# Prompt scores in two row halves: the 512-key chunks of an item's two maps issued in turn

## The chip, the core and the metric

The kernel runs on one core of a Trainium2 chip. The metric is the device time in microseconds (us) of one execution of the whole program. Engines are named as the profile names them: PE is TensorE's matmul, PEld its weight load, DVE is VectorE, ACT is ScalarE, POOL is GpSimd, SP is the queue that issues the transfers.

## What is computed

One inference step of a two-layer streaming encoder. Each layer normalizes its rows, projects them, runs two kinds of attention on prompt rows (1024 rows of one stream) and on sample rows (8 streams of 16 rows with 2048 cached keys each), and merges the two branches. The change touches the prompt's attention only. Cut to that:

```python
def diff_attn_block(q, k, v, q_pos, k_pos, lam):
    s = jnp.einsum('bqhmd,bkhmd->mbhqk', q, k).astype(jnp.float32) * (HEAD_DIM ** -0.5)
    mask = (k_pos[None, :] // CHUNK) <= (q_pos[:, None] // CHUNK)
    p = jax.nn.softmax(jnp.where(mask, s, NEG_INF), axis=-1)
    w = p[0] - lam * p[1]
    return jnp.einsum('bhqk,bkhe->bqhe', w.astype(v.dtype), v)

def sb_attn_block(q, k, v, q_pos, k_pos):
    z = jnp.einsum('bqhd,bkhd->bhqk', q, k).astype(jnp.float32) * (HEAD_DIM ** -0.5)
    mask = k_pos[None, :] < q_pos[:, None]
    log_fail = jnp.where(mask, jax.nn.log_sigmoid(-z), 0.0)
    after = lax.cumsum(log_fail, axis=3, reverse=True) - log_fail
    a = jnp.where(mask, jnp.exp(jax.nn.log_sigmoid(z) + after), 0.0)
    return jnp.einsum('bhqk,bkhd->bqhd', a.astype(v.dtype), v)
```

The first is differential attention: per head two maps of 64 dims (m = 0 and 1), each with its own softmax, whose difference weighs the values. The second is stick-breaking attention: 8 heads of 64 dims.

## The kernel before, in words

`build` runs two phases for each layer: `phase_mix` (projections, sample attention, prompt attention) and `phase_merge` (output projections). Within a phase every engine walks the same list of tokens, `PLAN`, made by `mix_plan`, and issues its own part of each token in that order. Each engine's program is in order; engines are tied by counting semaphores (`past(engine, name, value)` is a wait, `then_inc` an increment).

**The prompt's attention** is the list of steps of `attention_steps`, walked once for each of four head groups h = 1 to 4 in each layer, so eight times in all (called heads below). A head has 16 items n. Items 0 to 7 are differential attention: item n is the query block qb = n of 128 rows, its two maps are u = m = 0 and 1, and it sees (qb + 1) x 128 keys. Items 8 to 15 are stick-breaking: qb = n - 8, and the two "maps" are two heads of 64 dims. Both maps lie side by side in the same tiles: map 0 in partitions 0 to 63 and map 1 in partitions 64 to 127 of `qt_p` (queries) and `kt_p` (keys), both slices of A_kt. A score matmul thus uses 64 of the 128 rows of PE's array; the rows that a map uses are called its row half here. Map m's scores go to `sc[:, m, ...]`, two of the four banks of A_csc for each map. One matmul takes at most 512 keys (BLK), so items with more than 512 keys (qb 4 to 7) have two chunks for each map. The operands are f32, and one f32 matmul of the program stands in the trace as two MATMUL records (two passes), each with its weight load.

**The steps around the change**, for item n + 1 while item n is in work, in program order: "weights" of n on DVE; then for m = 0 and m = 1 "scores" (PE, line 514), for differential items "max" (DVE: a memset of the masked corner, line 808, and a minimum over the row, line 809), "functions" (ACT); then "values" of n - 1 (PE, line 535) and "out" (DVE, line 844 or 846), then the transposes "prob_t" of n (PE, line 490) with their copies (ACT line 658, DVE line 788). A few projection matmuls (line 569) are put between by the table `FILL`, nearly all of them in stick-breaking items.

- In differential items "functions" is one Exp per map (line 676, with the sum read behind it) that needs that map's minimum; its end releases that map's score banks (`p_s_free`). "weights" (lines 820, 821 and 823) needs both maps' Exp.
- In stick-breaking items "functions" is two Sigmoids per map (lines 682 and 683); the second releases the banks. A map's first Sigmoid waits until "weights" of the item before has used up that map's buffer. "weights" is a scan and a product per map (lines 835 and 836).

**The waits of "scores"** are line 511: map m of item n may start when "functions" of item n - 1 has released the banks of the same map m. Each map increments `p_qk_done` behind its own last chunk; "max" or "functions" of that map waits on that.

Of the kernel before, what the change touches and what calls it, by code (L numbers as in the profile page):

```python
# [15 lines left out]
P = 128  # L16
# [10 lines left out]
BLK = 512  # L27
# [53 lines left out]
ITEMS = 2 * NP_T  # L81
# [150 lines left out]
def phase_mix(nc, l, dram, const):  # L232
    scope, sbuf, psum = open_scope(nc, l)
    HD = HEAD_DIM
# [15 lines left out]
    with scope:  # L250
# [9 lines left out]
        S = {n: scope.enter_context(nc.semaphore(f"A{l}_{n}")) for n in names}  # L260
# [39 lines left out]
        qt_p, kt_p = slab(4), slab(5)  # L300
# [15 lines left out]
        sc = csc[:, :, :].rearrange("p (m k) c -> p m (k c)", m=2)  # L316
# [5 lines left out]
        def past(eng, name, value):  # L322

            if value > 0:
                eng.wait_ge(S[name], value)
# [10 lines left out]
        def copied(eng, h, r):  # L336

            for e in range(2):
                copied_one(eng, h, max(x for x in range(r + 1) if COPIER[x] == e))
# [5 lines left out]
        def samples_done(eng):  # L345

            eng.wait_ge(S["c_qk"], ITEMS_S)
            eng.wait_ge(S["c_free"], ITEMS_S)
            eng.wait_ge(S["round_free"], ROUNDS_S)
            eng.wait_ge(S["pv_done"], ITEMS_S * PVR)  # L350
            eng.wait_ge(S["c_o_ready"], ITEMS_S)
# [4 lines left out]
        with nc.Block() as block:  # L356
# [126 lines left out]
            def _(pe):  # L483
                def bank_free(h, r):

                    copied_one(pe, h, r - 2)

                def transpose_round(r, blocks):
                    for j, block_ in enumerate(blocks):
                        last = nc.tensor.transpose(turn[r % 2][:, j * P:(j + 1) * P], block_, ident[:, :])  # L490
                    last.then_inc(S["p_turned"], 1)

                def prompt(h, step):
                    kind, r = step[0], step[-1]
                    if kind == "slice_t":
                        _, a, which, half, r = step
                        if h == 1 and r == 0:
                            samples_done(pe)
                            pe.wait_ge(free[(TILES_ALONE - 1) % 2], (TILES_ALONE - 1) // 2 + 1)
                        bank_free(h, r)  # L500
                        if half == 0:
                            pe.wait_ge(S["p_nat_q" if which == 0 else "p_nat_k"], (h - 1) * 32 + 16 * (a + 1))
                        transpose_round(r, [nat[which][:, half * 4 + j, :] for j in range(4)])
                    elif kind == "scores":
                        _, n, m = step
                        a, qb = n // NP_T, n % NP_T
                        keys = (qb + 1) * P
                        if (qb, m) == (0, 0):
                            copied(pe, h, last_slice[a])

                        past(pe, "p_s_free", (h - 1) * (2 * ITEMS) + (2 * n + m - 1))
                        for c in range(0, keys, BLK):
                            e = min(keys, c + BLK)
                            last = nc.tensor.matmul(sc[:, m, c:e], qt_p[m * HD:(m + 1) * HD, qb * P:(qb + 1) * P],  # L514
                                                    kt_p[m * HD:(m + 1) * HD, c:e], start=True, stop=True)
                        last.then_inc(S["p_qk_done"], 1)
                    elif kind == "prob_t":
                        _, n, u, j, r = step
                        if j == 0:

                            pe.wait_ge(S["p_weights_ready"], (h - 1) * (2 * ITEMS) + (2 * n + (2 if n < NP_T else u + 1)))
                        bank_free(h, r)
                        transpose_round(r, [ew[n % 2][:, u, t * P:(t + 1) * P] for t in range(4 * j, min(4 * j + 4, n % NP_T + 1))])
                    elif kind == "values":
                        n = step[1]
                        a, qb = n // NP_T, n % NP_T
                        copied(pe, h, last_prob[n])

                        past(pe, "p_o_ready", (h - 1) * ITEMS + n)
                        if qb == 0:  # L530
                            pe.wait_ge(p_v_sems[a], h * 16)
                        for u in range(a + 1):
                            cols = slice(0, P) if a == 0 else slice(u * HD, (u + 1) * HD)
                            for j in range(qb + 1):
                                last = nc.tensor.matmul(ov[:, cols], wt[:, u, j * P:(j + 1) * P], nat_v[a][:, j, cols],  # L535
                                                        start=(j == 0), stop=(j == qb))
                        last.then_inc(S["p_pv_done"], 1)

                pe.wait_ge(const["loaded"], 16 * const["n_loads"])
                for token in PLAN:  # L540
                    kind, n = token[0], token[1]
                    if kind == "ht":
# [3 lines left out]
                        for half in range(2):  # L546
                            for k in range(HALF):
                                last = nc.tensor.transpose(csc[:, n % 2 * 2 + half, k * P:(k + 1) * P],
                                                           hn[:, (half * HALF + k) * P:(half * HALF + k + 1) * P], ident[:, :])
                            last.then_inc(S["ht_tr"], 1)  # L550
                    elif kind == "mm":
# [14 lines left out]
                        for kk in range(2):  # L566
                            k, cols = 2 * p + kk, slice(kk * BLK, (kk + 1) * BLK)
                            for j, (h, w) in enumerate(((ht_hi, w_hi), (ht_hi, w_lo), (ht_lo, w_hi))):
                                last = nc.tensor.matmul(acc[:, acc_bank(n), :], h[:, k, rows], w[:, slot, cols],  # L569
                                                        start=(k == 0 and j == 0), stop=(k == KC - 1 and j == 2))  # L570
# [4 lines left out]
                    elif kind == "scores":  # L575
# [7 lines left out]
                        for d in range(4):  # L583
                            for b in range(4):
                                for c in range(NC):
                                    o = (c * 4 + d) * 32
                                    quad = slice(32 * b, 32 * b + 32)
                                    last = nc.tensor.matmul(csc[32 * c:32 * c + 32, b, :], qkt[quad, 0, o:o + 32], kt[quad, :, o:o + 32],  # L588
                                                            start=(d == 0), stop=(d == 3))
                        last.then_inc(S["c_qk"], 1)  # L590
                    elif kind == "new_scores":
# [3 lines left out]
                        for d in range(4):  # L595
                            for c in range(NC):
                                o = (c * 4 + d) * 32
                                last = nc.tensor.matmul(tr[32 * c:32 * c + 32, 0:DEC_SEQ], qkt[0:32, 0, o:o + 32], qkt[0:32, 1, o:o + DEC_SEQ],
                                                        start=(d == 0), stop=(d == 3))
                        last.then_inc(S["turned"], 1)  # L600
                    elif kind == "prob_t":
# [4 lines left out]
                        if token[2] == 0:  # L606
                            last = nc.tensor.transpose(tr[0:DEC_SEQ, 0:P], probs[:, PAST_LEN:KEYS], ident[:, :])
                        else:
                            for j in range(PIECE):
                                o = ((token[2] - 1) * PIECE + j) * P  # L610
                                last = nc.tensor.transpose(tr[:, j * P:(j + 1) * P], probs[:, o:o + P], ident[:, :])  # L611
                        last.then_inc(S["turned"], 1)
                    elif kind == "values":
                        r = token[2]
                        pe.wait_ge(S["round_free"], ROUND["prob_t", n, r] + 1)
                        if r == 0:
                            pe.wait_ge(S["vn_in"], 16 * (n + 1))
                            if n:
                                pe.wait_ge(S["c_o_ready"], n)
                            for c in range(NC):  # L620
                                last = nc.tensor.matmul(ov[32 * c:32 * c + 32, 0:P], pt_new[:, 32 * c:32 * c + 32],
                                                        v_new[:, c * P:(c + 1) * P], start=True, stop=False)
                        else:
                            slot = (r - 1) % 2
                            pe.wait_ge(v_sems[slot], 16 * (2 * n + (r - 1) // 2 + 1))
                            for j in range(PIECE):
                                for c in range(NC):
                                    last = nc.tensor.matmul(ov[32 * c:32 * c + 32, 0:P], pt[:, slot, j, 32 * c:32 * c + 32],  # L628
                                                            v_in[:, slot, j, c * P:(c + 1) * P], start=False,
                                                            stop=(r == PVR - 1 and j == PIECE - 1))  # L630
                        last.then_inc(S["pv_done"], 1)
                    elif kind == "select":
                        pe.wait_ge(S["osc_ready"], n + 1)
                        nc.tensor.matmul(ov[0:HD, P:2 * P], pair_sum[:, :], osc[:, :], start=True, stop=True).then_inc(S["sel_done"], 1)
                    elif kind == "prompt":
                        prompt(n, token[2])
# [801 lines left out]
```

## Time and profile before

| | |
|---|---|
| time, median of 3 runs | 3037.23 us (3032.76 to 3044.52) |
| the profiled execution's own time | 3028.33 us |
| its span in the trace | 3026.5 us |
| PE busy | 2687.6 us, 89% of the span |
| DVE busy | 1594.0 us, 53% |
| ACT busy | 891.5 us, 29% |
| mean granted TensorE clock | 0.948 |

Heads lie at 837 to 1244 us (layer 0) and 2349 to 2767 us (layer 1) of the span. A busy PE includes matmuls that run side by side, and an engine's idle time matters only where something else waits for it: in the prompt's attention PE, DVE and ACT pass each item round a ring, so the reading goes item by item. The program's line numbers are those of the kernel before.

### The profile page before, as it was taken

The page shows a single profiled execution, that of the slowest core. Times are in us where ns is not written, and L with a number is a line of the kernel's source. Part 1 is how long each engine was busy: PE and PEld are TensorE (multiplying, and loading weights), DVE is VectorE, ACT ScalarE, POOL GpSimd, SP SyncE. Part 2 cuts the span into 40 slices and gives each one's busy share as a digit, 9 for nine tenths or more (in the row PEclk, how much of TensorE's full clock was granted, in tenths as well). Part 3 has the DMA queues.
Part 4 walks back from the last instruction along what each step waited for, and adds up shares of the span by engine and source line. Part 5 has one row for each costly group of instructions (what it writes and reads, how often), then busy time and mean ns, then how long its engine had stood idle before and what let it go on. Part 6 is the DMA issues. An engine that isn't in the chain of part 4 may idle for free. (4 is left out here: it accounts for less than half of the span.)

```text
span 3026.5 us, 50396 instructions
## 1 busy us (share of the span) xinstructions
PE 2687.6 (89%) x21040; PEld 2050.4 (68%) x21040; DVE 1594.0 (53%) x2127; ACT 891.5 (29%) x1537; POOL 101.0 (3%) x260
## 2 busy tenths in 40 slices
PE   6978999889998998789969789998899988997898
PEld 5755767667766766668857567666677666665687
DVE  5634444453366676565356344444533766766653
ACT  4112222222244454320031222222222444543211
POOL 0000000000010110100000000000000101100000
PEclk9989999999999999889979899999999999998899
DMA  5267787667621211254252778866676211114432
GB/s 209 92 259 261 290 297 252 224 241 238 218 64 48 61 43 39 96 179 139 83 208 90 258 269 302 290 248 221 241 251 205 63 55 55 43 40 148 146 133 83
DMA packets 263610, 505.85 MB, mean 167 GB/s; under 512 B 39904, under 2 KB 110688, under 8 KB 247008
## 3 DMA queue, kind: packets, MB, share of 16 engines
q1 hardware_dynamic: 263392, 502.73, 48.0%
q8 instruction: 163, 2.67, 0.4%
q14 instruction: 55, 0.45, 0.1%
HBM read 427.14 MB, written 75.50 MB: 166 GB/s over the span
## 5 line engine op out<-in xcount | busy, mean ns | idle before, releaser
L569 PE MATMUL A_acc<-A_w_hi,A_ht_hi 128*128 128x512 f32 x1728 | 730.8, 423 | 22.3 <-DVE A_ht_lo L900 14.3
L569 PE MATMUL A_acc<-A_w_lo,A_ht_hi 128*128 128x512 f32 x1728 | 687.2, 398 | 0.0
L569 PE MATMUL A_acc<-A_w_hi,A_ht_lo 128*128 128x512 f32 x1728 | 687.0, 398 | 0.0
L569 PEld LDWEIGHTS A_acc<-A_w_hi,A_ht_hi 128*128 128x128 f32 x1728 | 334.0, 193 | 113.2 <-issue 22.5
L569 PEld LDWEIGHTS A_acc<-A_w_hi,A_ht_lo 128*128 128x128 f32 x1728 | 332.0, 192 | 75.4
L569 PEld LDWEIGHTS A_acc<-A_w_lo,A_ht_hi 128*128 128x128 f32 x1728 | 334.6, 194 | 56.5
L919 DVE STREAM_TRANSPOSE A_kt<-A_kt 128x2048 f32<-128x2048 f32 x128 | 293.5, 2303 | 94.7 <-DMA A_kt<-in_cache_da_k 70.5
L535 PEld LDWEIGHTS A_ov<-A_kt,A_probs 128*128 128x128 f32 x1728 | 214.6, 200 | 71.9 <-issue 48.7
L535 PE MATMUL A_ov<-A_kt,A_probs 128*128 128x64 f32 (+1 forms) x1728 | 235.1, 290 | 10.0 <-ACT A_probs L658 7.8
L514 PE MATMUL A_csc<-A_kt 64*128 64x512 f32 (+3 forms) x768 | 216.7, 563 | 23.3 <-ACT A_v L676 23.3
L904 DVE TENSOR_TENSOR A_w_lo<-A_w_raw,A_w_hi 128x1024 fp32r<-128x1024 f32 x96 | 116.1, 1218 | 221.1 <-ACT A_w_hi L714 220.9
L722 ACT ACTIVATE A_stage<-A_acc 128x512 f32<-128x512 f32 x180 | 107.4, 597 | 358.7 <-PE A_acc L569 226.5
L628 PE MATMUL A_ov<-A_v,A_pt 128*32 128x128 f32 x4096 | 142.6, 280 | 47.2 <-ACT A_pt L764 28.4
L714 ACT ACTIVATE A_w_hi<-A_w_raw 128x1024 fp32r<-128x1024 f32 x96 | 100.8, 1058 | 249.4 <-DMA A_w_raw<-in_w_in 135.1
L835 DVE TENSOR_TENSOR_SCAN A_fail<-A_kt 128x255 f32<-128x255 f32 (+7 forms) x128 | 172.4, 1347 | 0.3 <-issue 0.3
L764 ACT ACTIVATE A_pt<-A_tr 128x512 f32<-128x512 f32 x128 | 76.2, 595 | 311.3 <-PE A_tr L611 311.3
L628 PEld LDWEIGHTS A_ov<-A_v,A_pt 128*32 128x32 f32 x4096 | 106.4, 111 | 90.0 <-issue 53.6
L514 PEld LDWEIGHTS A_csc<-A_kt 64*128 64x128 f32 x768 | 98.2, 201 | 99.9 <-issue 57.3
L588 PE MATMUL A_csc<-A_kt,A_qkt 32*32 32x512 f32 x4096 | 142.8, 597 | 0.0
L676 ACT ACTIVATE A_v<-A_csc,B_stats 128x256 f32<-128x256 f32 (+7 forms) x128 | 94.8, 741 | 138.8 <-DVE B_stats L809 134.8
L772 POOL TENSOR_SCALAR_AFFINE_SELECT A_kt<-A_kt 128x128 f32<-128x128 f32 x128 | 46.9, 366 | 2629.0 <-ACT A_kt L682 2628.5
L682 ACT ACTIVATE A_kt<-A_csc 128x256 f32<-128x256 f32 (+7 forms) x128 | 83.5, 652 | 164.5 <-DVE A_v L836 144.7
(134 smaller groups left out, 3270.7 us busy)
## 6 DMA issues: line engine op xcount, KB each, us to landing
A_kt<-in_cache_da_k SPq DMA_DIRECT2D x64, 1024.0 KB, 10.5
A_v<-in_cache_da_v SPq DMA_DIRECT2D x64, 1024.0 KB, 5.8
A_kt<-in_cache_sb_k SPq DMA_DIRECT2D x64, 1024.0 KB, 12.1
A_v<-in_cache_sb_v SPq DMA_DIRECT2D x64, 1024.0 KB, 5.6
A_w_raw<-in_w_in SPq DMA_DIRECT2D x96, 512.0 KB, 4.4
tmp_gates<-A_stage SPq DMA_DIRECT2D x72, 256.0 KB, 2.4
D_gate<-tmp_gates SPq DMA_DIRECT2D x72, 256.0 KB, 3.5
D_w_raw<-in_w_merge SPq DMA_DIRECT2D x32, 512.0 KB, 5.7
```

Source lines behind the costliest of these rows:

```text
L514: last = nc.tensor.matmul(sc[:, m, c:e], qt_p[m * HD:(m + 1) * HD, qb * P:(qb + 1) * P], kt_p[m * HD:(m + 1) * HD, c:e], start=True, stop= ...
L535: last = nc.tensor.matmul(ov[:, cols], wt[:, u, j * P:(j + 1) * P], nat_v[a][:, j, cols], start=(j == 0), stop=(j == qb))
L569: last = nc.tensor.matmul(acc[:, acc_bank(n), :], h[:, k, rows], w[:, slot, cols], start=(k == 0 and j == 0), stop=(k == KC - 1 and j == 2))
L588: last = nc.tensor.matmul(csc[32 * c:32 * c + 32, b, :], qkt[quad, 0, o:o + 32], kt[quad, :, o:o + 32], start=(d == 0), stop=(d == 3))
L628: last = nc.tensor.matmul(ov[32 * c:32 * c + 32, 0:P], pt[:, slot, j, 32 * c:32 * c + 32], v_in[:, slot, j, c * P:(c + 1) * P], start=Fals ...
L676: nc.scalar.activation(e, z, ACT.Exp, scale=-1.0, bias=stats[n % 2][:, m:m + 1], accum_out=stats[n % 2][:, 2 + m:3 + m]).then_inc(S["p_s_f ...
L682: nc.scalar.activation(fun[:, m, 0:keys], z, ACT.Sigmoid).then_inc(S["p_raw_ready"], 1)
L714: nc.scalar.activation(w_hi[:, n % WSLOTS, :], w_raw[:, n % 2, :], ACT.Copy).then_inc(S["w_hi_done"], 1)
L722: ins = nc.scalar.activation(stage[:, n % 2, :], acc[:, acc_bank(n), :], ACT.Sigmoid if gate else ACT.Copy)
L835: step_(nc.vector.tensor_tensor_scan(out_, in_, in_, 1.0, ALU.mult, ALU.bypass))
L904: nc.vector.tensor_tensor(w_lo[:, n % WSLOTS, :], w_raw[:, n % 2, :], w_hi[:, n % WSLOTS, :].bitcast(F32), ALU.subtract).then_inc(S["w_lo_ ...
L919: nc.vector.transpose(keys, keys).then_inc(S["key_turned"], 1)
```

## The change

In the score step the loop over maps moves inside the loop over 512-key chunks, and both maps are issued at the step of map 0. One wait stands ahead of both maps in place of one for each: it is for the release that map 1 waited for before. Each map still increments `p_qk_done` behind its own last chunk. The step of map 1 issues nothing on PE. The programs of DVE, ACT, POOL and SP have the same instructions and waits in the same order.

```diff
-                        past(pe, "p_s_free", (h - 1) * (2 * ITEMS) + (2 * n + m - 1))
-                        for c in range(0, keys, BLK):
-                            e = min(keys, c + BLK)
-                            last = nc.tensor.matmul(sc[:, m, c:e], qt_p[m * HD:(m + 1) * HD, qb * P:(qb + 1) * P],
-                                                    kt_p[m * HD:(m + 1) * HD, c:e], start=True, stop=True)
-                        last.then_inc(S["p_qk_done"], 1)
+                        if m == 0:
+                            past(pe, "p_s_free", (h - 1) * (2 * ITEMS) + 2 * n)
+                            for c in range(0, keys, BLK):
+                                e = min(keys, c + BLK)
+                                for u in range(2):
+                                    last = nc.tensor.matmul(sc[:, u, c:e], qt_p[u * HD:(u + 1) * HD, qb * P:(qb + 1) * P],
+                                                            kt_p[u * HD:(u + 1) * HD, c:e], start=True, stop=True)
+                                    if e == keys:
+                                        last.then_inc(S["p_qk_done"], 1)
```

PE at differential item 6 of layer 0's first head (896 keys: a chunk of 512 and one of 384), before. A_csc<-A_kt are the scores, A_ov the values of item 4, A_tr and A_acc the transposes of item 5:

```order
2662 L490 MATMUL A_tr<-ident,A_v 128x128 [waits A0_p_f_a,A0_p_weights_ready]
2663 L490 MATMUL A_tr<-ident,A_v 128x128 x3
2664 L490 MATMUL A_acc<-ident,A_v 128x128 [waits A0_p_f_v]
2665 L514 MATMUL A_csc<-A_kt 128x512 [waits A0_p_s_free]
2666 L514 MATMUL A_csc<-A_kt 128x384
2667 L514 MATMUL A_csc<-A_kt 128x512 [waits A0_p_s_free]
2668 L514 MATMUL A_csc<-A_kt 128x384
2669 L535 MATMUL A_ov<-A_kt,A_probs 128x128 [waits A0_p_o_ready,A0_p_f_v,A0_p_f_a]
```

The same place on PE in the changed kernel, where lines 514 and 535 have become 516 and 538:

```order
2663 L490 MATMUL A_tr<-ident,A_v 128x128 [waits A0_p_f_a,A0_p_weights_ready]
2664 L490 MATMUL A_tr<-ident,A_v 128x128 x3
2665 L490 MATMUL A_acc<-ident,A_v 128x128 [waits A0_p_f_v]
2666 L516 MATMUL A_csc<-A_kt 128x512 [waits A0_p_s_free]
2667 L516 MATMUL A_csc<-A_kt 128x512
2668 L516 MATMUL A_csc<-A_kt 128x384 x2
2669 L538 MATMUL A_ov<-A_kt,A_probs 128x128 [waits A0_p_o_ready,A0_p_f_v,A0_p_f_a]
```

Map 1's first chunk moved ahead of map 0's second, and map 1's wait moved to the front of all four.

PE at differential item 3 of the same head (512 keys, one chunk for each map), before; item 4's scores follow at the end:

```order
2643 L514 MATMUL A_csc<-A_kt 128x512 [waits A0_p_s_free] x2
2644 L535 MATMUL A_ov<-A_kt,A_probs 128x128 [waits A0_p_o_ready,A0_p_f_v,A0_p_f_a]
2645 L535 MATMUL A_ov<-A_kt,A_probs 128x128
2646 L490 MATMUL A_tr<-ident,A_v 128x128 [waits A0_p_f_a,A0_p_weights_ready]
2647 L490 MATMUL A_tr<-ident,A_v 128x128 x2
2648 L514 MATMUL A_csc<-A_kt 128x512 [waits A0_p_s_free]
2649 L514 MATMUL A_csc<-A_kt 128x128
```

And in the changed kernel:

```order
2645 L516 MATMUL A_csc<-A_kt 128x512 [waits A0_p_s_free]
2646 L516 MATMUL A_csc<-A_kt 128x512
2647 L538 MATMUL A_ov<-A_kt,A_probs 128x128 [waits A0_p_o_ready,A0_p_f_v,A0_p_f_a]
2648 L538 MATMUL A_ov<-A_kt,A_probs 128x128
2649 L490 MATMUL A_tr<-ident,A_v 128x128 [waits A0_p_f_a,A0_p_weights_ready]
2650 L490 MATMUL A_tr<-ident,A_v 128x128 x2
2651 L516 MATMUL A_csc<-A_kt 128x512 [waits A0_p_s_free]
```

Here no matmul moved: of the two waits (one for each map) the one on map 1's release is left, ahead of map 0.

## Rows read from the trace of the kernel before

**Rows 1.** Page of the profile, costliest groups: the score matmuls (busy us, mean ns | idle).

```profile
L514 PE MATMUL A_csc<-A_kt 64*128 64x512 f32 (+3 forms) x768 | 216.7, 563 | 23.3 <-ACT A_v L676 23.3
```

**Rows 2.** Line 514, both engines: idle time ahead of it, us and times.

```profile
  ACT A_v L676: 61.5, 96
```

**Rows 3.** Timeline, PE, stick-breaking items 11, 12, 14, 15: start, length, what, [idle before].

```profile
991.38 1.13 PE L514 MATMUL A_csc<-A_kt 64*128 64x512 f32 x4
...
995.68 1.79 PE L514 MATMUL A_csc<-A_kt 64*128 64x512 f32 x8
...
1009.37 1.78 PE L514 MATMUL A_csc<-A_kt 64*128 64x512 f32 x8
...
1019.44 1.99 PE L514 MATMUL A_csc<-A_kt 64*128 64x512 f32 x8
```

**Rows 4.** Timeline, ACT, around stick-breaking item 12.

```profile
995.49 0.59 ACT L683 ACTIVATE A_v<-A_csc 128x512 f32<-128x512 f32 x1
...
998.35 0.70 ACT L682 ACTIVATE A_kt<-A_csc 128x640 f32<-128x640 f32 x1 [1.89 <-DVE A_v L836]
```

**Rows 5.** Timeline, PE, differential items 0 to 7 of layer 0's second head.

```profile
941.99 0.49 PE L514 MATMUL A_csc<-A_kt 64*128 64x128 f32 x4
...
947.44 1.42 PE L514 MATMUL A_csc<-A_kt 64*128 64x384 f32 x4 [0.98 <-ACT A_v L676]
...
950.82 2.72 PE L514 MATMUL A_csc<-A_kt 64*128 64x512 f32 x4 [1.03 <-ACT A_v L676]
...
955.26 2.61 PE L514 MATMUL A_csc<-A_kt 64*128 64x512 f32 x8
...
959.85 2.47 PE L514 MATMUL A_csc<-A_kt 64*128 64x512 f32 x8 [0.67 <-ACT A_v L676]
...
964.40 2.81 PE L514 MATMUL A_csc<-A_kt 64*128 64x512 f32 x8 [0.45 <-ACT A_v L676]
...
969.45 3.16 PE L514 MATMUL A_csc<-A_kt 64*128 64x512 f32 x8 [0.27 <-ACT A_v L676]
...
976.82 0.66 PE L490 MATMUL A_tr<-ident,A_kt 128*128 128x128 f32 x4 [0.51 <-ACT A_probs L658]
```

**Rows 6.** Timeline, ACT, the two Exps' ends of item 6 of that head.

```profile
969.21 0.19 ACT L676 ACTIVATION_READ_ACCUMULATOR A_v<-A_csc,B_stats 128x1 f32 x1
...
970.39 0.19 ACT L676 ACTIVATION_READ_ACCUMULATOR A_v<-A_csc,B_stats 128x1 f32 x1
```

**Rows 7.** Timeline, DVE, map 0's memset of items 0 and 2 to 7, same head.

```profile
942.56 0.11 DVE L808 MEMSET A_csc<- 64x64 f32 x1 [1.09 <-PE A_csc L514]
...
949.30 0.11 DVE L808 MEMSET A_csc<- 64x64 f32 x1
...
952.83 0.11 DVE L808 MEMSET A_csc<- 64x64 f32 x1 [0.23 <-PE A_csc L514]
...
957.84 0.11 DVE L808 MEMSET A_csc<- 64x64 f32 x1 [1.22 <-PE A_csc L514]
...
962.15 0.11 DVE L808 MEMSET A_csc<- 64x64 f32 x1
...
966.97 0.11 DVE L808 MEMSET A_csc<- 64x64 f32 x1
...
971.14 1.15 DVE L823 SCALAR_TENSOR_TENSOR A_v<-A_v,B_stats 128x896 f32<-128x896 f32 x1
972.29 0.11 DVE L808 MEMSET A_csc<- 64x64 f32 x1
```

**Rows 8.** Timelines, PE and DVE: item 7 of the last head, scores and map 0's memset.

```profile
2691.56 3.16 PE L514 MATMUL A_csc<-A_kt 64*128 64x512 f32 x8 [0.27 <-ACT A_v L676]
...
2694.39 0.11 DVE L808 MEMSET A_csc<- 64x64 f32 x1
```

**Rows 9.** By stretch, score matmuls: us, PE busy (x), PEld busy (x), PEclk, DMA share, GB/s.

```profile
951.02:957.84 6.82, 5.10 (x12) 2.16 (x11) 0.50 0.08 23
957.84:975.00 17.16, 8.48 (x25) 3.72 (x24) 1.00 0.04 11
```

## The prediction

> **What bounds the kernel now.** I read first how large the thing changed is: the score matmuls are 216.7 us of PE's busy time [rows 1], and ahead of them PE or its weight load stood idle for 61.5 us in 96 places until an Exp had released the score banks [rows 2]. So the places to look at are the differential items; next I read the timeline of one head's items on PE, ACT and DVE, then the stick-breaking items for comparison.
>
> The first thing to see is that **the two row halves already work side by side**. In stick-breaking items 14 and 15 nothing holds the scores back, and all eight records, both maps together, take 1.78 and 1.99 us [rows 3]. What one map alone takes is to be had from differential item 7: its map 1 may start when item 6's second Exp has been read out, at 970.39 + 0.19 = 970.58, and PE starts 0.05 later (map 0: release at 969.21 + 0.19 = 969.40, first record at 969.45 [rows 5, 6]). From 970.63 to the end of the records at 969.45 + 3.16 = 972.61 [rows 5] is 1.98 us, for one map with the same 1024 keys. Two maps take what one takes, although the program issues map 0's two chunks ahead of map 1's: when its wait allows it, map 1 does not queue behind map 0's second chunk.
>
> The second thing is who waits in a differential item. PE ends item 7's scores at 972.61. DVE has by then ended "weights" of item 6 (971.14 + 1.15 = 972.29) and begins map 0's memset at once, without idle time [rows 7]; map 1's comes after map 0's minimum. So the ring is Exp of map 1, weights on DVE, both minima on DVE, Exp of map 1: **DVE and ACT set the pace, and map 0's scores arrive in time because they start one Exp ahead of map 1's**. Only in items 3 and 4 does DVE wait for PE, 0.23 and 1.22 us [rows 7]; there the granted clock is 0.50, the lower of TensorE's two levels (1.2 GHz in place of 2.4), and 1.00 from item 5 on [rows 9].
>
> **The change, part by part.** *The order of the chunks.* It touches items with two chunks. If both maps are free to start, the trace already has them side by side, 1.99 us against 1.98 for one: worth 0.0 us. No form changes, and no matmul is added or taken away.
>
> On this the Trainium skill speaks against the row: "TensorE: Matmul & The Clock Gate", Part 3 ("What overlaps and what doesn't"), says that matmuls are in strict order of the program in start and end. By that, map 1's first chunk could not begin before map 0's second, the old order would cost long items most of a map, and the new one would win it back. The 1.99 us of item 15 disagree with that, so it enters as a rival only.
>
> *One wait in place of two.* The wait left is map 1's. Map 1 therefore starts where it starts now, and PE ends an item's scores where it ends now, so nothing behind them on PE (values, transposes, projection matmuls) moves by this alone. Map 0 loses its head start: it now runs beside map 1 and ends when map 1 ends. At item 7 the head start is 970.63 - 969.45 = 1.18 us. The work that hides part of that is DVE's weights step. What is queued behind map 0's scores: on DVE its memset and minimum, behind them map 1's; on ACT both Exps and then the copies of the transposes; on PE the next item's scores.
>
> The price of an item is thus: end of the score records now, plus the lag to DVE, less the present start of map 0's memset. The lag is 0.08 us, from item 0, where DVE waits for PE: 942.56 - (941.99 + 0.49) [rows 5, 7]. For the second head [rows 5, 7]:
>
> - item 2: 947.44 + 1.42 + 0.08 = 948.94, before 949.30: hidden, 0
> - item 3: 950.82 + 2.72 + 0.08 = 953.62, less 952.83: 0.79
> - item 4: 955.26 + 2.61 + 0.08 = 957.95, less 957.84: 0.11 (both maps start nearly together now)
> - item 5: 959.85 + 2.47 + 0.08 = 962.40, less 962.15: 0.25
> - item 6: 964.40 + 2.81 + 0.08 = 967.29, less 966.97: 0.32
> - item 7: 969.45 + 3.16 + 0.08 = 972.69, less 972.29: 0.40
>
> That is 1.87 us. Items 0 and 1 start both maps together: 0. Each delay moves the Exps, and with them the next item's release and weights, so the delays of a head add up. The same subtraction over the 40 items 3 to 7 of the eight heads gives 1.6 to 2.0 us a head and **14.4 us in all**; the last of them, item 7 of the last head, has 2691.56 + 3.16 + 0.08 - 2694.39 = 0.41 [rows 8]. Behind item 7 nothing takes it up: the transposes for the stick-breaking items already wait 0.51 us for ACT's copy, which stands behind the last Exp [rows 5].
>
> *Stick-breaking items.* Items 11, 14 and 15 start both maps at once: 0. Item 12 starts map 0 early now: item 11's last Sigmoid ends at 995.49 + 0.59 = 996.08 [rows 4], the records begin at 995.68 [rows 3], so map 0 will begin some 0.45 us later. PE still ends at 995.68 + 1.79 = 997.47, and ACT does not take the scores before 998.35, since it waits for DVE's product [rows 4]. Cover 0.9 us, price 0; item 13 goes likewise.
>
> *Bounds.* From below: if the delays were absorbed, 0; a gain has no room, since the end of a score step is map 1's and that does not move. From above: without the cover of the weights step item 7 would cost 1.18 in place of 0.40; nothing takes DVE's weights step away, so that end is left out. What can move either way is the clock in items 3 and 4: with it at 1.00, item 3's 0.79 falls to nearly nothing; with it at 0.50 for longer, items 5 to 7 cost more. I take 14.4 and 9 to 22 as its own range.
>
> **The rivals.**
>
> *The clock falls for longer.* PE now has longer pure waits ahead of items 5 to 7 (item 7: 0.27 us plus the 1.18 that map 0 filled). For: the clock is at half in each head's early items. Against: items 5 to 7 run at 1.00 now [rows 9], and the matmuls between two items are as many as before. Price: one more dip as long as the one now, 6.82 us [rows 9], spans 1.4 items (item to item 969.45 - 964.40 = 5.05); each score step there takes twice its 1.78 to 1.99, so 1.4 x 1.9 = 2.6 a head, 21 in all: 3028.3 + 14.4 + 21 = 3064 on the profiled execution, 3072 on the median.
>
> *Absorbed.* Some of the delay goes into idle time of the ring that I take for bound. For: 61.5 us of idle time stand there [rows 2]. Against: item 7's memset follows the weights step without a gap [rows 7]. 0 to 7 us: 3037 to 3044 on the median.
>
> *The dip goes away (not slower).* Both halves working together make PE denser, and the clock stays at 1.00 in items 3 and 4. Item 4 would then take, from its map 1's release on, what item 12 of the same 640 keys takes: 997.47 - (996.08 + 0.05) = 1.34 in place of 2.61 [rows 3 to 5]; its memset would come at 955.26 + 1.34 + 0.08 = 956.68, or 0.1 later for the release, 1.1 us earlier than now. Item 3 would take 1.13 as item 11 does [rows 3], which leaves it no delay worth counting. Against 0.25 + 0.32 + 0.40 = 0.97 in items 5 to 7 that is -0.1 a head, -1 us, 3036. It decides as soon as the clock is 1.00 through items 3 and 4 of every head. Against: the waits ahead grow.
>
> *The order of issue binds after all (faster).* If matmuls started strictly in the program's order, map 1 would begin only with map 0's last record of four, three quarters of 1.98 = 1.5 us late in an item of 1024 keys; in turn, one record or 0.5 late. 1.0 us saved, in at most 64 long items (four of each kind in eight heads): 64 us at most, if all of it stood on the ring, 2973. The Trainium skill's sentence above is this rival's ground; rows 3 are against it.
>
> **How the numbers follow.** Forecast 0.76, longer dip 0.09, absorbed 0.08, dip gone 0.05, order binds 0.02. The profiled execution's own time, 3028.33, is 8.9 us below the median of the runs, so the sum is 3028.33 + 14.4 = 3042.7 there and 3037.23 + 14.4 = **3051.6** on the median: 0.47% slower. A measurement of this kernel tells a change from none at about 0.5%, 15.2 us, which lies in the middle of my own range: about half of the forecast's 0.76 (0.37) and the longer dip (0.09) are slower, the other half (0.39) with absorbed (0.08) and dip gone (0.05) is the same, 0.02 faster. The range takes the forecast's 9 to 22 with some us for the runs' own spread: 3039 to 3064; the longer dip, most of the dip gone and part of absorbed stay out.
>
> **What would show it.** In the changed trace, in items 5 to 7 of each head: the score records take 1.5 to 2.0 us in place of 2.5 to 3.2 and PE's idle time before them grows by about 0.9 to 1.2; DVE's memset of map 0 gets an idle time before it of 0.25 to 0.40 that waits for PE; items are further apart by that much, and a head's differential part is 1.6 to 2.0 us longer. Stick-breaking items keep their lengths. It would be wrong if the memset still followed the weights step directly, if items 14 and 15 took less than 1.78 and 1.99, or if the granted clock in items 5 to 7 were no longer 1.00.

## The result, and the profile after

The changed kernel took 3061.72 us (median of 5 runs, 3053.1 to 3063.4) against 3036.15 us for the kernel before (5 runs, 3032.76 to 3044.52). The measurement's own ratio of fast runs, which is not the quotient of the two medians (1.0084), is 1.0058 with an interval of 1.0036 to 1.0081: slower, and the ratio lies just beyond 0.5%. Measured once more in the series of the experiments, it was 3051.0 against 3039.85 us, 1.0042 (1.0028 to 1.0057). The profiled execution after is one of 3061.72 us, with a span of 3060.0 and a mean granted clock of 0.943 (before 0.948).

From the page of the profile after: busy time of each engine, and the score matmuls (busy us, mean ns | idle before).

```profile
PE 2660.9 (87%) x21040; PEld 2033.8 (66%) x21040; DVE 1593.7 (52%) x2127; ACT 890.1 (29%) x1537; POOL 100.7 (3%) x260
...
L516 PE MATMUL A_csc<-A_kt 64*128 64x512 f32 (+3 forms) x768 | 171.5, 553 | 74.6 <-ACT A_v L679 69.3
```

Line 514 has become 516, line 676 is now 679, line 808 is 811. The score matmuls are busy for 171.5 us in place of 216.7 and idle ahead of them for 74.6 in place of 23.3 [rows 1]. That is no saving: the same 768 records lie closer together, and PE stands still before them instead of doing one map at a time.

The view of line 516, both engines: what ended the idle time ahead of it (us, times), and who waited for the scores.

```profile
  ACT A_v L679: 153.7, 102
...
  ACT A_v L686: 15.8, 40
...
  DVE A_csc L811: 34.3, 52
```

The idle time until an Exp has released the banks is 153.7 us where it was 61.5 [rows 2]. Its new victim is the last line: DVE's memset now waits for the scores 52 times, 34.3 us; in the same view of before it was 26 times:

```profile
  DVE A_csc L808: 22.9, 26
```

The 15.8 us behind line 686 (before: line 683) lie in stick-breaking items, where PE now waits for a Sigmoid; a run below shows that they cost nothing that can be measured.

Timeline, PE, after: differential items 2 to 7 of layer 0's second head, then stick-breaking items 12, 14 and 15 (start, length, what, [idle before]).

```profile
958.47 0.92 PE L516 MATMUL A_csc<-A_kt 64*128 64x384 f32 x4 [1.49 <-ACT A_v L679]
961.99 2.08 PE L516 MATMUL A_csc<-A_kt 64*128 64x512 f32 x4 [1.43 <-ACT A_v L679]
966.68 1.35 PE L516 MATMUL A_csc<-A_kt 64*128 64x512 f32 x8 [0.83 <-ACT A_v L679]
971.02 1.56 PE L516 MATMUL A_csc<-A_kt 64*128 64x512 f32 x8 [1.69 <-ACT A_v L679]
975.95 1.77 PE L516 MATMUL A_csc<-A_kt 64*128 64x512 f32 x8 [1.73 <-ACT A_v L679]
981.47 1.99 PE L516 MATMUL A_csc<-A_kt 64*128 64x512 f32 x8 [1.78 <-ACT A_v L679]
...
1008.83 1.35 PE L516 MATMUL A_csc<-A_kt 64*128 64x512 f32 x8 [0.38 <-ACT A_v L686]
...
1022.08 1.77 PE L516 MATMUL A_csc<-A_kt 64*128 64x512 f32 x8
1032.14 1.99 PE L516 MATMUL A_csc<-A_kt 64*128 64x512 f32 x8
```

Items 5 to 7 take 1.56, 1.77 and 1.99 us in place of 2.47, 2.81 and 3.16 [rows 5], after longer waits. Stick-breaking items 14 and 15 take 1.77 and 1.99 us, and 1.78 and 1.99 before [rows 3]: there the new order changes nothing.

Timeline, DVE, after, same head: map 0's memset of items 3 to 7.

```profile
964.14 0.11 DVE L811 MEMSET A_csc<- 64x64 f32 x1 [1.03 <-PE A_csc L516]
...
968.11 0.11 DVE L811 MEMSET A_csc<- 64x64 f32 x1 [0.17 <-PE A_csc L516]
...
972.66 0.11 DVE L811 MEMSET A_csc<- 64x64 f32 x1 [0.25 <-PE A_csc L516]
...
977.80 0.11 DVE L811 MEMSET A_csc<- 64x64 f32 x1 [0.33 <-PE A_csc L516]
...
983.53 0.11 DVE L811 MEMSET A_csc<- 64x64 f32 x1 [0.41 <-PE A_csc L516]
```

In items 5, 6 and 7 the memset followed the weights step without a gap [rows 7]; now it waits 0.25, 0.33 and 0.41 us for PE.

Timeline, ACT, after: reads behind map 1's Exp in items 5, 6 and 7.

```profile
975.71 0.19 ACT L679 ACTIVATION_READ_ACCUMULATOR A_v<-A_csc,B_stats 128x1 f32 x1
...
981.22 0.19 ACT L679 ACTIVATION_READ_ACCUMULATOR A_v<-A_csc,B_stats 128x1 f32 x1
...
987.32 0.19 ACT L679 ACTIVATION_READ_ACCUMULATOR A_v<-A_csc,B_stats 128x1 f32 x1
```

The same reads of items 5 and 7 before (item 6 has 970.39 [rows 6]):

```profile
965.20 0.19 ACT L676 ACTIVATION_READ_ACCUMULATOR A_v<-A_csc,B_stats 128x1 f32 x1
...
976.09 0.19 ACT L676 ACTIVATION_READ_ACCUMULATOR A_v<-A_csc,B_stats 128x1 f32 x1
```

From one such read to the next is the ring's length, called an item's period below. Item 6 has 981.22 - 975.71 = 5.51 us and item 7 has 6.10; before they had 5.19 and 5.70. The gaps on DVE went into the periods in full.

**Where the 33.5 us between the two spans lie** (starts of the score records). In the eight differential parts, item 0 to item 8: 314.9 to 327.2, +12.3. Of these, 10.9 are in the periods of items 1 to 7; the other 1.4 lie behind item 7's last read in the second head, where the clock falls once more ahead of item 8. Ahead of the first prompt score: +8.9, which is not the change's, as the second profile of the changed kernel shows (836.9 us there, 837.8 before). In the six parts from item 8 to the next head: 398.3 to 407.2, +8.9. The rest: +3.4.

By stretch, from item 7's last read to item 8's scores in the second head, before and after: us, busy time of PE, PEld, DVE, ACT, POOL (x), PEclk, DMA share, GB/s.

```profile
976.09:981.63 5.54, 3.73 (x23) 2.73 (x22) 1.77 (x5) 3.64 (x7) 0.00 (x0) 1.00 0.19 66
...
987.32:994.32 7.00, 4.96 (x22) 4.02 (x23) 2.35 (x5) 3.65 (x7) 0.00 (x0) 0.76 0.18 62
```

By stretch, the first of before, the second of after, ahead of the first prompt score (columns as above).

```profile
0.00:837.70 837.70, 743.08 (x7342) 560.33 (x7342) 382.65 (x375) 210.92 (x326) 0.20 (x4) 0.96 0.66 234
...
0.00:846.60 846.60, 748.11 (x7342) 564.25 (x7342) 382.79 (x375) 210.82 (x326) 0.20 (x4) 0.96 0.66 231
```

The counts on every engine are equal: the same work, 8.9 us longer in this one execution. A span alone would have charged the change with it.

### The profile page after: what moved, and what is told of

It reads as the page before. It is cut to its first block and busy times, and to the rows that moved or that the text cites. A ratio compares the mean times of both kernels' runs of the same rounds, so it can differ in the third digit from the quotient of the medians.

```text
span 3060.0 us, 50396 instructions
## 1 busy us (share of the span) xinstructions
PE 2660.9 (87%) x21040; PEld 2033.8 (66%) x21040; DVE 1593.7 (52%) x2127; ACT 890.1 (29%) x1537; POOL 100.7 (3%) x260
## 5 line engine op out<-in xcount | busy, mean ns | idle before, releaser
L572 PEld LDWEIGHTS A_acc<-A_w_hi,A_ht_hi 128*128 128x128 f32 x1728 | 335.4, 194 | 114.1 <-issue 23.3
L538 PEld LDWEIGHTS A_ov<-A_kt,A_probs 128*128 128x128 f32 x1728 | 222.0, 206 | 72.3 <-issue 48.7
L538 PE MATMUL A_ov<-A_kt,A_probs 128*128 128x64 f32 (+1 forms) x1728 | 242.7, 296 | 10.0 <-ACT A_probs L661 7.8
L516 PE MATMUL A_csc<-A_kt 64*128 64x512 f32 (+3 forms) x768 | 171.5, 553 | 74.6 <-ACT A_v L679 69.3
L516 PEld LDWEIGHTS A_csc<-A_kt 64*128 64x128 f32 x768 | 66.9, 196 | 139.1 <-ACT A_v L679 84.4
## 6 DMA issues: line engine op xcount, KB each, us to landing
A_kt<-in_cache_sb_k SPq DMA_DIRECT2D x64, 1024.0 KB, 12.3
```

Source lines behind the costliest of these rows:

```text
L516: last = nc.tensor.matmul(sc[:, u, c:e], qt_p[u * HD:(u + 1) * HD, qb * P:(qb + 1) * P], kt_p[u * HD:(u + 1) * HD, c:e], start=True, stop= ...
```

## The experiments

**Theories.** A, the prediction's: the order of the chunks is worth nothing, the one wait costs all of it, through map 0's lost head start, and DVE's weights step covers the larger part of that. B: the order matters, since matmuls of the two halves queue behind each other. C: the loss comes through the clock, not through DVE's waits.

### The order alone, with both waits

```diff
+                        if m == 0:
+                            for c in range(0, keys, BLK):
+                                e = min(keys, c + BLK)
+                                for u in range(2):
+                                    if c == 0:
+                                        past(pe, "p_s_free", (h - 1) * (2 * ITEMS) + (2 * n + u - 1))
```

> The chunks in turn as in the changed kernel, but each map keeps its own wait, ahead of its own first chunk. Lost head start as the cause: map 0's first chunk starts at map 0's release again, its second chunk stands behind map 1's wait and comes at most 0.2 us late in items 6 and 7, which DVE's weights step hides; time as the kernel before, ratio 0.998 to 1.002, differential part of a head 39.0 to 39.7 us. Rival, the order of the chunks itself costs (both halves in lockstep): as the changed kernel, ratio about 1.006, differential part about 41 us.

3036.07 us (12 runs) against 3039.85 (29 runs): 0.9993 (0.9976 to 1.0010). Second head, PE: items 5 to 7; DVE: map 0's memset of items 6 and 7.

```profile
958.06 2.47 PE L517 MATMUL A_csc<-A_kt 64*128 64x512 f32 x8
962.61 2.82 PE L517 MATMUL A_csc<-A_kt 64*128 64x512 f32 x8 [0.45 <-ACT A_v L680]
967.66 3.16 PE L517 MATMUL A_csc<-A_kt 64*128 64x512 f32 x8 [0.27 <-ACT A_v L680]
```

```profile
965.18 0.11 DVE L812 MEMSET A_csc<- 64x64 f32 x1
...
970.50 0.11 DVE L812 MEMSET A_csc<- 64x64 f32 x1
```

The lengths are those of before [rows 5], the memsets wait for nothing. The order by itself is worth nothing that can be measured. Two heads have differential parts of 41.0 and 40.9 us, over the 39.7 that was expected at most: in both the clock fell behind item 7's last read (such a fall is called a dip below). So this dip comes with the old waits too.

### The wait alone, in the old order

```diff
-                        past(pe, "p_s_free", (h - 1) * (2 * ITEMS) + (2 * n + m - 1))
+                        past(pe, "p_s_free", (h - 1) * (2 * ITEMS) + 2 * n)
```

> The order of before, map by map, but map 0 too waits for map 1's release: the change's wait without its order. Lost head start as the cause: as the changed kernel, ratio 1.004 to 1.008, differential part of a head 40 to 42 us, score records of item 7 about 2.0 us for both maps together. Rival, the order costs: as the kernel before, ratio 1.000. Rival, matmuls run strictly in the program's order: slower than the changed kernel, item 7's scores 3.3 us.

3060.64 us (6 runs): 1.0072 (1.0046 to 1.0097). Item 7 of the second head on PE, and map 0's memset on DVE.

```profile
976.34 1.99 PE L514 MATMUL A_csc<-A_kt 64*128 64x512 f32 x8 [1.77 <-ACT A_v L676]
```

```profile
978.40 0.11 DVE L808 MEMSET A_csc<- 64x64 f32 x1 [0.41 <-PE A_csc L514]
```

The same wait of 0.41 us, and in items 5 to 7 of all heads the same periods, as the whole change. So the wait accounts for the loss; and two maps issued one behind the other take 1.99 us together, once neither waits. That refutes B in the very place, a differential item, where the prediction had to take it from stick-breaking items.

### The wait in stick-breaking items only

```diff
+                        past(pe, "p_s_free", (h - 1) * (2 * ITEMS) + (2 * n if n >= NP_T else 2 * n + m - 1))
```

> The kernel before with the single, later wait in the stick-breaking items 8 to 15 alone. Lost head start as the cause, hidden where ACT waits for DVE anyway: items 12 and 13 start map 0 about 0.4 us later and nothing else moves; ratio 0.998 to 1.002. Rival, any delay of map 0 costs: 2 items of 0.4 us in eight heads, 6 us, ratio 1.002, or more if the clock falls for it.

3035.25 us (12 runs): 0.9995 (0.9979 to 1.0011). Item 12 of the second head on PE, and the first Sigmoid of it on ACT.

```profile
990.48 1.36 PE L514 MATMUL A_csc<-A_kt 64*128 64x512 f32 x8 [0.38 <-ACT A_v L683]
```

```profile
992.70 0.70 ACT L682 ACTIVATE A_kt<-A_csc 128x640 f32<-128x640 f32 x1 [1.89 <-DVE A_v L836]
```

PE waits 0.38 us more, and ACT waits for DVE's product 1.89 us as before [rows 4]. From item 8's scores to item 15's the eight heads take 296.4 us in this profile, and 296.3 before. So the wait costs nothing that can be measured in stick-breaking items (the interval ends at +3.3 us), and the loss comes from the differential items.

### The changed kernel again

No edit: the changed kernel beside the three above.

> The changed kernel once more, on the chip of the other three. Lost head start as the cause: differential parts 12 us longer in all than the kernel before, time 12 to 18 us longer; the stretch ahead of the first prompt scores, whose program is the same, between 836 and 848 us as it falls, not always 9 us longer. Rival, the change costs some 10 us outside the differential items too: the stretch ahead and the stick-breaking parts are longer by 9 us each again.

3051.0 us (12 runs, 3044.78 to 3060.62): 1.0042 (1.0028 to 1.0057). Periods of items 5 to 7, and DVE's waits in them, repeat to 0.01 us. The differential parts are 330.8 us, 15.9 longer than before where 12 were expected: 12.8 are in the periods of items 1 to 7, and 3.1 behind item 7 of the first and the fifth head, where the clock fell once more. Ahead of the first prompt score there is no loss. From item 8 to the next head the six parts are 10.7 us longer than before again, as the rival expected for them; the part on the prediction comes back to this. Between this and the wait alone (1.0072) the intervals overlap, so no difference between them is claimed.

### A longer cover on DVE

If DVE's weights step hides part of the lost head start, a longer step must hide all of it. Both kernels got a clear of a buffer behind the weights of items 4 to 6, which no result needs:

```diff
                                 .then_inc(S["p_weights_ready"], 2)
+                            if 4 <= n < 7:
+                                nc.vector.memset(surv[:, 0, 0:768], 0.0)
```

In the kernel before:

> The kernel before with a longer cover: behind the weights step of differential items 4, 5 and 6 DVE also clears 768 unused columns, some d = 0.4 to 0.9 us (an estimate, from the memset of 64 columns in 0.11 us and DVE's copies). Lost head start behind the weights step as the price: items 5, 6 and 7 (Exp of map 1 to Exp of map 1) become longer by d, from 4.68, 5.19, 5.69 us. Read from the profile.

In the changed kernel:

> The changed kernel with the same longer cover. Lost head start behind the weights step as the price: with d over 0.41 us the scores are there before DVE is, so items 5, 6 and 7 take what they take in the kernel before with the longer cover, and no memset of map 0 waits for PE there; the 0.25, 0.32 and 0.41 us between the two are gone. Rival, the single wait costs in another place (PE, ACT or the release itself): the items stay longer than those of the kernel before with the cover by 0.25 to 0.41 us each.

One execution each: 3062.73 and 3074.52 us. In before, the periods of items 5 to 7 became 5.49, 6.00 and 6.50, each 0.81 longer. In the changed kernel items 5 and 6 have 5.49 and 6.00 as well, wherever the clock held (the last head has 6.37 for item 6 in both kernels): the waits of 0.25 and 0.33 us are gone. Second head, before with the clear: PE, item 7, and DVE, map 0's memset of it.

```profile
976.23 3.16 PE L514 MATMUL A_csc<-A_kt 64*128 64x512 f32 x8 [1.08 <-ACT A_v L676]
```

```profile
979.88 0.11 DVE L808 MEMSET A_csc<- 64x64 f32 x1
```

Second head, changed kernel with the clear: PE, items 6 and 7.

```profile
970.18 1.77 PE L516 MATMUL A_csc<-A_kt 64*128 64x512 f32 x8 [2.30 <-ACT A_v L679]
...
976.18 3.57 PE L516 MATMUL A_csc<-A_kt 64*128 64x512 f32 x8 [2.26 <-ACT A_v L679]
```

DVE, map 0's memset of items 6 and 7:

```profile
972.52 0.11 DVE L811 MEMSET A_csc<- 64x64 f32 x1
...
979.83 0.11 DVE L811 MEMSET A_csc<- 64x64 f32 x1 [1.19 <-PE A_csc L516]
```

By stretch, from item 4's scores on, and around item 7's scores (columns as above):

```profile
960.34:975.90 15.56, 9.59 (x63) 6.46 (x63) 13.52 (x29) 6.54 (x13) 0.00 (x0) 1.00 0.04 13
976.00:980.00 4.00, 3.82 (x10) 1.50 (x11) 2.37 (x6) 0.62 (x3) 0.00 (x0) 0.57 0.06 16
```

At item 6 the memset follows the clear directly: the cover works as theory A says. At item 7 the expectation failed: after waits of 2.30 and 2.26 us the clock is at its lower level, the records take 3.57 in place of 1.99 us, and DVE waits 1.19 us in spite of its longer step. In all eight heads item 6 or item 7 went this way (periods 6.90 and 7.10, or 7.68 to 7.78). In the two heads where it was item 6, item 7 has 6.50 as in before with the clear, without a wait. In before with the same clear DVE waits for PE in none of these items, though the clock fell in item 6 of two heads there too. That is the prediction's rival "the clock falls for longer", in a kernel whose items are 0.8 us and whose pure waits are half a microsecond longer than those of the change. In the score steps of the changed kernel itself it did not happen.

### Matmuls moved to where the clock falls

The clock was at half in items 3 and 4 of before [rows 9]. `FILL` puts projection matmuls ahead of item 1's scores; half of them were moved one item later, into the kernel before:

```diff
-FILL = {("scores", 0, 0): 1, ("scores", 1, 0): 2, ("slice_t", 1, 0, 0): 1, ("scores", 8, 0): 1,
+FILL = {("scores", 0, 0): 1, ("scores", 1, 0): 1, ("scores", 2, 0): 1, ("slice_t", 1, 0, 0): 1, ("scores", 8, 0): 1,
```

> The kernel before with one of the two quarter blocks of projection matmuls (six matmuls) moved from ahead of item 1's scores to ahead of item 2's, where PE waits 0.98 us. If the clock's fall to 0.50 in items 3 and 4 comes from too little work in items 1 to 3, and spreading it helps, DVE's waits of 0.38 and 1.07 us there go away in some heads: up to 1.4 us a head, 11 us, ratio 0.996 to 1.000. If the fall only moves: same or up to 1.003.

3022.98 us (4 runs) against 3039.51 (13): 0.9941 (0.9919 to 0.9963), faster than both kernels. PE, items 3 and 4 of the second head:

```profile
948.70 1.77 PE L514 MATMUL A_csc<-A_kt 64*128 64x512 f32 x4 [1.03 <-ACT A_v L676]
952.23 2.12 PE L514 MATMUL A_csc<-A_kt 64*128 64x512 f32 x8 [0.80 <-ACT A_v L676]
```

By stretch, items 3 to 7:

```profile
951.50:968.70 17.20, 15.13 (x71) 9.35 (x71) 14.56 (x32) 8.77 (x19) 0.00 (x0) 1.00 0.05 15
```

The clock stays at 1.00, item 4 takes 2.12 us in place of 2.61, DVE waits for PE in none of items 1 to 7 of any head, and the periods of items 3 to 7 are 3.67, 4.18, 4.68, 5.19 and 5.70 in all eight heads. The differential parts are 301.8 us where they were 314.9. The gain is larger than was expected (0.996 to 1.000). The same half moved one item further, ahead of item 3:

```diff
-FILL = {("scores", 0, 0): 1, ("scores", 1, 0): 2, ("slice_t", 1, 0, 0): 1, ("scores", 8, 0): 1,
+FILL = {("scores", 0, 0): 1, ("scores", 1, 0): 1, ("scores", 3, 0): 1, ("slice_t", 1, 0, 0): 1, ("scores", 8, 0): 1,
```

> As the kernel with the fill ahead of item 2, but the quarter block goes ahead of item 3's scores, where PE waits 1.03 us. If the clock stays at 1.00 through items 3 and 4: up to 11 us faster, ratio 0.996 to 1.000. If the fall comes one item earlier in its place, items 2 and 3 take the loss: 1.000 to 1.004.

3037.15 us (10 runs): 1.0001 (0.9987 to 1.0016). Item 4 is then free of the dip, but item 3 pays: periods of 5.01 to 6.39 in six of the eight heads, with DVE waiting 1.34 to 2.70 us for its scores.

### The change on top of the moved matmuls

The edit that gained, made in the changed kernel:

```diff
-FILL = {("scores", 0, 0): 1, ("scores", 1, 0): 2, ("slice_t", 1, 0, 0): 1, ("scores", 8, 0): 1,
+FILL = {("scores", 0, 0): 1, ("scores", 1, 0): 1, ("scores", 2, 0): 1, ("slice_t", 1, 0, 0): 1, ("scores", 8, 0): 1,
```

> The changed kernel with the quarter block of projection matmuls moved from item 1 to item 2. Lost head start behind the weights step: with the clock at 1.00 in all differential items, items 5, 6 and 7 still take 4.93, 5.51 and 6.10 us against 4.68, 5.19 and 5.69; items 3 and 4 lose 0.05 to 0.2 each (scores of one map 1.13 and 1.34 us against a weights step of about 1.1 and 1.3), so 1.1 to 1.4 us a head and 9 to 11 us against the same fill without the change. Rival, the longer pure waits let the clock fall again: items 3 or 4 at 4.7 and 5.5 us in several heads, 15 us and more.

and the faster kernel without the change beside it, on the same chip:

> The kernel before with the same moved quarter block, once more, on the same chip: ratio 0.992 to 0.997 to the kernel before; differential items 3 and 4 at 3.67 and 4.18 us in all eight heads.

3044.02 us (10 runs), 1.0034 (1.0013 to 1.0054), and 3015.95 us (5 runs), 0.9932 (0.9907 to 0.9957), both against 3035.68 (14). Here the change costs 28 us, where theory A expected 9 to 11; the rival of the falling clock came true. In the one head where the clock holds through these items, items 1 to 7 add up to 30.47 us against 29.24, +1.23, which is theory A's waits. In the other seven the clock falls again in items 3, 4 or 5. PE, items 3 and 4 of the second head, and the memset of item 4 on DVE:

```profile
953.89 1.28 PE L516 MATMUL A_csc<-A_kt 64*128 64x512 f32 x4 [1.68 <-ACT A_v L679]
957.78 2.51 PE L516 MATMUL A_csc<-A_kt 64*128 64x512 f32 x8 [0.82 <-ACT A_v L679]
```

```profile
960.36 0.11 DVE L811 MEMSET A_csc<- 64x64 f32 x1 [1.33 <-PE A_csc L516]
```

So C, no part of the loss in items 5 to 7 of the changed kernel, is about half of it once the kernel before keeps its clock: the differential parts are 322.9 against 302.7 us, 20.2 more, of which 8 x 1.23 = 9.8 are the waits at full clock. Of the other 10.4, 4.6 lie behind item 7, where the clock fell in four heads against one. Another 6.8 us lie between item 8 and the next head (405.3 against 398.5). In the faster kernel without the change, items 3 and 4 kept 3.67 and 4.18 us in seven heads; in the second the clock fell (4.94 in item 4), where all eight were expected to hold.

## Why the prediction was right, and where it was off

The forecast was 3051.6 us, 0.47% slower, with a range of 3039 to 3064. The two comparisons gave 0.58% and 0.42%; the sign and the mechanism held, with one term of the sum mis-sized. Which side of 0.5% the change lies on is left as open by the two measurements as by the forecast's nearly even chances.

- **The row halves work side by side, so the order is worth nothing.** Right. The wait alone gives 1.99 us for both maps in differential item 7, the order alone 0.9993. The Trainium skill, "TensorE: Matmul & The Clock Gate", Part 3 ("What overlaps and what doesn't"), has matmuls start and end strictly in the program's order; for matmuls on different row halves these runs disagree with it. Issued map by map, the two maps together take no longer than one (1.99 against 1.98 us).
- **Price of an item: lost head start less DVE's cover.** Right. Items 5, 6 and 7: 0.25, 0.32 and 0.40 forecast; DVE waits 0.25, 0.33 and 0.41. The sixth head, whose dip lies alike in both kernels, has 32.63 us for items 1 to 7 against 30.76, +1.87, what the forecast's subtraction gives for it too. The second head, the one worked out in the prediction, has only 31.83 against 31.11, +0.73: its items 5 to 7 paid as forecast, but its dip moved. With more cover the price at items 5 and 6 goes to zero.
- **The sum of 14.4 us.** A little too large: items 1 to 7 of the eight heads went from 249.1 to 260.0 us, +10.9, in the first profile and to 261.9, +12.8, in the second. The mis-sized term is items 3 and 4, which the prediction left at the lower clock as they stood. By stretch, after, second head: the dip, and what follows it.

```profile
959.40:966.20 6.80, 5.02 (x15) 2.61 (x15) 5.21 (x15) 2.45 (x7) 0.00 (x0) 0.50 0.05 14
966.20:983.50 17.30, 11.62 (x72) 7.27 (x73) 13.66 (x30) 7.73 (x17) 0.00 (x0) 1.00 0.05 15
```

The dip is as long as before, 6.80 against 6.82 us [rows 9], but it ends 0.48 us ahead of item 4's scores (966.20, 966.68), where before it ended 2.58 us behind their start (957.84, 955.26). Item 4 then has a period of 4.34, where before it had 5.06 to 5.44. That was so in 4 of the 8 heads of the first profile and in 2 of the second, and there items 3 and 4 together are 0.25 us shorter than before. In the others they are 0.89 to 1.09 us longer, near the forecast's terms for them (0.90 in the second head: 0.79 + 0.11). The rival "the dip goes away" had seen what item 4 would win, but as all or nothing.

- **Behind item 7 the delays pass on whole.** Right where the clock holds: from item 7's last read to item 8's scores it is 5.5 us in both kernels. But a dip of the clock there added 1.4 us in one head of the first profile and 3.1 us in two heads of the second, for which the prediction had no term. Kernels with the old waits have that dip as well (two heads with the order alone, none in the profile of before), so it is not shown to be the change's.
- **A head's differential part, 1.6 to 2.0 us longer.** The dip that moved and the one behind item 7 spread it: 0.7 to 2.2 in the first profile, 0.8 to 3.7 in the second.
- **Stick-breaking items: 0.** Held, 0.9995. Items 14 and 15 keep their lengths, and from item 8's scores to item 15's the eight heads take 296.4 us in the changed kernel, 296.3 before. What stays open is the +8.9 us between item 8 and the next head: all of it lies behind item 15's scores. The six parts take 64.7 to 64.9 us where the clock holds (67.9 in a layer's second head) and 2.0 to 3.6 more where it dips there; before has one such dip, the changed kernel four. By stretch, third head's part, before and after:

```profile
1093.00:1158.00 65.00, 60.21 (x392) 47.80 (x393) 43.26 (x60) 28.19 (x50) 12.59 (x32) 1.00 0.16 49
...
1106.00:1175.00 69.00, 64.75 (x397) 51.59 (x397) 43.80 (x60) 28.18 (x50) 12.56 (x32) 0.93 0.15 46
```

  Kernels with the old waits there have 398.3 to 406.0 us for the six parts and one to three such dips, kernels with the later wait 404.2 to 409.0 and three or four, in one profiled execution of each. Whether the later wait makes such a dip more frequent isn't settled: the kernel with that wait in stick-breaking items only has 405.8 and three dips, and its runs take no longer than those of before. The profile of before, with the fewest dips, is of an execution some 8 us faster than the median of its runs.

- **PE's idle time ahead of items 5 to 7 grows by 0.9 to 1.2.** Too small: it grew by 1.02, 1.28 and 1.51 (1.69 - 0.67, 1.73 - 0.45, 1.78 - 0.27). The working took in the head start of map 0 and forgot that the release itself also comes later, by the delay of the item before: at item 7, 1.18 + 0.33 = 1.51.
- **The clock falls for longer (0.09).** It did not in the changed kernel: 1.00 through the scores of items 5 to 7. But the distance was smaller than "items 5 to 7 run at 1.00 now" made it look: items longer by 0.8 us, with waits longer by half a microsecond, lost it in every head, and so did, in seven heads of eight, the same change on a kernel with another place for some matmuls.
- **The measured 3061.72 us** is 10 us above the forecast, near the end of the range. In the profiled execution 8.9 us of it lie ahead of the first prompt score; in the second measurement's profile nothing of that is there, and the median is 3051.0. That the forecast meets this median within 1 us is in part luck: the medians lie 11.2 us apart there and 25.6 in the first comparison, for a sum of 14.4, and in the first profile stretches outside it (ahead of the prompt, behind items 7 and 15) grew by more than the sum.

## What to carry to other kernels

When two waits become one, ask what the earlier one let start, and which engine was busy meanwhile: the price is the lost head start less that cover, item by item, and it can be read from the timelines of three engines before anything is built. Less busy time on an engine that waits for others is not a gain: here PE's score time fell by 45 us and the kernel lost. Where the granted clock dips in a ring of short items, moving a few matmuls to just ahead of the dip may be worth more than any order within the items, and it must be measured, since one item further it was worth nothing.

## What the runs showed of the hardware that was not expected

Half of one `FILL` entry, one item later, kept TensorE at its higher level through the scores of items 3 to 7 of all eight heads (0.9941), and of seven of eight heads in the repetition (0.9932); two items later it gained nothing (1.0001). Pure waits of 1.73 to 1.78 us ahead of items 6 and 7, whose scores took 1.77 and 1.99 us, left the clock at 1.00 there in all eight heads of the changed kernel, while with waits of about 2.3 us, in longer items, it fell in item 6 or 7 of all eight. Yet with the matmuls moved, waits of 1.61 to 1.69 us went ahead of falls in items 3 to 5, and in the kernel before with the clear, waits of 1.25 and 1.26 us ahead of falls in item 6 of two heads. So the length of one wait does not decide it, and what does is left open.
